# Second attention of a fused two-block kernel: values in columns and four transposes, rotary halves swapped by DMA

**Profile.** The page is one execution under the profiler, slowest core; times in us unless marked ns, Lnnn a source line. Parts: engine busy times, 40 slices in busy tenths (PEclk is TensorE's granted clock), DMA queues, the critical chain, the costliest instruction groups (busy, mean ns, idle before and its releaser), DMA issues.

```text
span 1672.7 us, 26096 instructions
## 1 busy us (share of the span) xinstructions
PE 1644.9 (98%) x10241; PEld 1430.5 (86%) x10241; DVE 1109.2 (66%) x1666; ACT 774.6 (46%) x1292; POOL 191.9 (11%) x193
## 2 busy tenths in 40 slices
PE   7999999999999999999999999999999999999998
PEld 5777687888989989989899887777887899998997
DVE  4888766456757677767768526765455777586773
ACT  3565644223525575525345423554543554253553
POOL 0110210011022011010110231011000200101102
PEclk9999999999999999999999999999999999999999
DMA  9733137356388578464764155222236865537721
GB/s 333 240 131 127 38 99 225 106 159 168 97 218 209 146 164 196 135 143 124 209 159 115 38 145 110 64 60 65 76 100 184 211 159 142 150 80 199 178 87 51
DMA packets 287645, 235.79 MB, mean 141 GB/s; under 512 B 16523, under 2 KB 272455, under 8 KB 287511
## 3 DMA queue, kind: packets, MB, share of 16 engines
q1 hardware_dynamic: 250416, 185.10, 35.3%
q0 software_dynamic: 36752, 48.95, 16.4%
q10 hardware_dynamic: 360, 0.13, 0.0%
HBM read 226.28 MB, written 6.36 MB: 139 GB/s over the span
## 4 chain that ended last, share of the span: by engine, by line
PE 56%; DVE 2%; ACT 1%; DMA 1%; issue 1%; DVEq 0%; ACTq 0%
PE psum L730 10%; PE psum L731 10%; PE psum L732 10%; PE psum L1079 8%; PE psum L1082 8%; PE psum L1081 8%; PE psum L1229 1%; PE psum L1194 1%; PE psum L1249 1%; DMA w_raw<-in_w_out 1%; ACT ring_hi L1682 0%; DVE ring_lo L2271 0%; DVE w_lo L2031 0%; DVE part_raw L2279 0%; PE psum L1167 0%
## 5 line engine op out<-in xcount | busy, mean ns | idle before, releaser
L2271 DVE TENSOR_TENSOR ring_lo<-part_raw,ring_hi 128x1024 fp32r<-128x1024 f32 (+1 forms) x291 | 349.0, 1200 | 166.2 <-ACT ring_hi L1682 165.2
L1682 ACT ACTIVATE ring_hi<-part_raw 128x1024 fp32r<-128x1024 f32 (+1 forms) x291 | 300.5, 1038 | 312.4 <-PE psum L732 211.7
L1079 PE MATMUL psum<-h_hi,ring_hi 128*128 128x256 f32 x928 | 262.9, 283 | 1.8 <-ACT sq L1803 1.8
L1082 PE MATMUL psum<-h_hi,ring_lo 128*128 128x256 f32 x928 | 262.6, 283 | 0.0
L1081 PE MATMUL psum<-h_lo,ring_hi 128*128 128x256 f32 x928 | 262.6, 283 | 0.0
L730 PE MATMUL psum<-hid_hi,ring_hi 128*128 128x512 f32 (+1 forms) x536 | 207.3, 387 | 0.5 <-DVE x_res L2546 0.5
L731 PE MATMUL psum<-hid_lo,ring_hi 128*128 128x512 f32 (+1 forms) x536 | 206.9, 386 | 0.0
L732 PE MATMUL psum<-hid_hi,ring_lo 128*128 128x512 f32 (+1 forms) x536 | 206.8, 386 | 0.0
L1079 PE MATMUL psum<-n_hi,ring_hi 128*128 128x256 f32 x696 | 197.6, 284 | 3.1 <-DVE n_lo L2514 2.4
L1081 PE MATMUL psum<-n_lo,ring_hi 128*128 128x256 f32 x696 | 196.9, 283 | 0.0
L1082 PE MATMUL psum<-n_hi,ring_lo 128*128 128x256 f32 x696 | 196.9, 283 | 0.0
(11 more groups left out here) (332 smaller groups left out, 2828.4 us busy)
## 6 DMA issues: line engine op xcount, KB each, us to landing
part_raw<-in_ffn_w_up SPq DMA_DIRECT2D x66, 512.0 KB, 4.9
part_raw<-in_w_gate_up SPq DMA_DIRECT2D x51, 512.0 KB, 5.4
w_raw<-in_w_in SPq DMA_DIRECT2D x50, 512.0 KB, 3.7
part_raw<-in_ffn_w_gate SPq DMA_DIRECT2D x44, 512.0 KB, 6.3
part_raw<-in_ffn_w_down SPq DMA_DIRECT2D x32, 512.0 KB, 4.9
part_raw<-in_ffn_w_gate POOLq DMA_DIRECT2D x22, 512.0 KB, 7.6
part_raw<-in_ffn_w_up POOLq DMA_DIRECT2D x22, 512.0 KB, 9.8
sq<-in_w_ada SPq DMA_DIRECT2D x20, 512.0 KB, 4.8
```

The source lines that it names most:

```text
L1079: pe.matmul(o, a_hi, b_hi, start=fresh, stop=False, skip_group_check=True)
L1082: last = pe.matmul(o, a_lo, b_hi, start=False, stop=True, skip_group_check=True)
L1682: act.activation(ring_hi[slot][:, 0:n], pool_raw[s_][b][:, 0:n], ACT.Identity).then_inc(f_high, 1)
L2271: dve.tensor_tensor(ring_lo[slot][:, 0:n], raw_[:, 0:n], ring_hi[slot][:, 0:n].bitcast(F32), ALU.subtract).then_inc(f_ready, 1)
```

**Timings so far.**

- median of 3 runs: 1678.75 us (1675.83 to 1683.13)
- profiled execution, its span: 1672.7 us
- PE busy over the span: 98%
- DVE, ACT busy over the span: 66%, 46%
- PE busy from 986.4 to 997.1 us: 10.70 of 10.70 us
- PE busy from 1002.65 to 1028 us: 25.35 of 25.35 us
- PE busy from 1028 to 1060 us, DVE, ACT: 31.23, 24.23, 14.84 of 32.00 us
- ACT, high part of one slab from 1002.94 us on: 1.06 us
- DVE, multiply of 128x512 (eviction, sine, cosine, sum): 0.68 to 0.69 us
- ACT, `vb` out of PSUM in four pieces: 1.15 us
- PE, four transposes of 128x128 at 1035.37 us: 0.53 us to the next matmul
- ACT, table load ahead of the first Exp, at 1022.14 us: 1.28 us
- granted TensorE clock in all of these stretches: 1.00

**Computes.**

```python
def rope(x, pos):
    half = x.shape[-1] // 2
    ...
    x1 = x[..., :half].astype(jnp.float32)
    x2 = x[..., half:].astype(jnp.float32)
    out = jnp.concatenate([x1 * cos - x2 * sin, x2 * cos + x1 * sin], axis=-1)
    return out.astype(x.dtype)
...
    u = rms_norm(h, mix_norm[l])
    z = u @ w_in[l]
    qa, ka, va, qb, kb, vb, ga, gb = jnp.split(z, SPLITS, axis=-1)
    ...
    qb = rope(qb.reshape(B, T, NB_HEADS, HEAD_DIM), pos)
    kb = rope(kb.reshape(B, T, NB_KV_HEADS, HEAD_DIM), pos)
    vb = vb.reshape(B, T, NB_KV_HEADS, HEAD_DIM)
    yb = windowed_gqa_sink(qb, kb, vb, sink_logit[l])
```

**Modification.** The values `vb` are made as the keys are, channels on the partitions; ACT copies them out as `vb_cols`, and after `kb` TensorE turns them with four transposes, from which ACT writes `vb`. The permutation matrix and its five multiplies are gone. For each of `kb` and the four `qb`, ACT issues four DMAs from SBUF to SBUF, 32 partitions by 512 floats each, which write the swapped halves to `swapped`; DVE multiplies that by the sine. In ACT's program the four issues for the keys stand between the splits of slabs 42 and 43, and those for query group c after the split of slab 44 + c - 1 (for c = 0 after slab 43 and the `vb` evictions), each behind a wait for the eviction of what is swapped.

```diff
-            s = S_PROJ2 + 4
-            await_slab(s)
-            b = take("vb")
+            whole("vb", S_PROJ2 + 4)
+            whole("kb", S_PROJ2 + 5)
+            wait_emptied(pe, "vb")
+            b = take("vb_turned")
             for i in range(TT):
-                for k in range(KD):
-                    w = tile(s, k)
-                    last = three(psum[:, b, P * i:P * i + P], h_hi[:, k, P * i:P * i + P], h_lo[:, k, P * i:P * i + P],
-                                 *w, k == 0, k == KD - 1)
-            last.then_inc(w_used, 1)
-
-            def rope_turn(name, src, n):
-
-                pe.wait_ge(turn_landed, 16)
-                pe.wait_ge(roped, n)
-                b = take(name)
-                pe.matmul(psum[:, b, :], turn_m[:, :], src, start=True, stop=True).then_inc(filled[b], 1)
-
-            whole("kb", S_PROJ2 + 5)
+                last = pe.transpose(psum[:, b, P * i:P * i + P], vb_cols[:, P * i:P * i + P], ident[:, :])
+            last.then_inc(filled[b], 1)
             for c in range(4):
                 whole(("qb", c), S_QB + c)
-                if c == 0:
-                    rope_turn("kb_turn", kb[:, :], 1)
-                else:
-                    rope_turn(("qb_turn", c - 1), qb[:, c - 1, :], 1 + 2 * c)
...
-                if t == 3:
-                    rope_turn(("qb_turn", 3), qb[:, 3, :], 9)
...
             b = wait_filled(act, "vb")
-            for i in range(TT):
-                last = act.activation(vb[:, i, :], psum[:, b, P * i:P * i + P], ACT.Identity, scale=rcol[:, 4 + i:5 + i])
-            last.then_inc(emptied[b], 1)
-            for s in range(S_QB, S_QB + 5):
-                split_high(s)
+            act.activation(vb_cols[:, :], psum[:, b, :], ACT.Copy).then_inc(emptied[b], 1)
+
+            def swap_halves(n):
+
+                act.wait_ge(roped, 1 + 2 * n)
+                src = qb[:, n - 1, :] if n else kb[:, :]
+                for r in range(0, P, DH // 2):
+                    to = r + DH // 2 if r % DH == 0 else r - DH // 2
+                    act.dma_start(swapped[to:to + DH // 2, :], src[r:r + DH // 2, :]).then_inc(swap_landed, 16)
+
+            def keep_vb():
+
+                b = wait_filled(act, "vb_turned")
+                for i in range(TT):
+                    last = act.activation(vb[:, i, :], psum[:, b, P * i:P * i + P], ACT.Identity, scale=rcol[:, 4 + i:5 + i])
+                last.then_inc(emptied[b], 1)
+
+            split_high(S_QB)
+            swap_halves(0)
+            split_high(S_QB + 1)
+            keep_vb()
+            for c in range(4):
+                if c:
+                    split_high(S_QB + c + 1)
+                swap_halves(c + 1)
...
-            def embed(name, dst):
-
-                b = wait_filled(dve, name)
-                dve.tensor_tensor(z_t, psum[:, b, :], sin_sb[:, :], ALU.mult).then_inc(emptied[b], 1)
+            def embed(n, dst):
+
+                dve.wait_ge(swap_landed, 16 * 4 * (n + 1))
+                dve.tensor_tensor(z_t, swapped[:, :], sin_sb[:, :], ALU.mult).then_inc(dve_step, 1)
+                steps.n += 1
                 done(dve.tensor_tensor(z_c, dst, cos_sb[:, :], ALU.mult))
-                wait_emptied(dve, name)
                 dve.tensor_tensor(dst, z_t, z_c, ALU.add).then_inc(roped, 1)
```

More of the change, by code:

```diff
@@ L87, in constants @@
     f = p % DH
-    turn = np.zeros((P, P), np.float32)
-    turn[p, np.where(f < DH // 2, p + DH // 2, p - DH // 2)] = 1.0
-    out["k_turn"] = turn
     out["k_dist"] = np.abs(p[:, None] - np.arange(2 * T - P)[None, :] + T - P).astype(np.float32)
@@ L173, in program @@
         ident = place("ident", [P, P])
-        turn_m = place("turn_m", [P, P])
         rows = place("rows", [P, P])
@@ L262, in program @@
         ZA_AT = NEAR_AT + (2 * 2 * 3 * ROWS * 2 * COLS + 2 * ROWS * SPAN + 2 * 10 * P) * BYTES
+        swapped = place("swapped", [P, T], F32, ZA_AT + 2 * size4 + 2 * 2 * 2 * 3 * P * BYTES // 2)
+        vb_cols = place("vb_cols", [P, T], F32, OVER - 2 * T * BYTES - T * BYTES)
         ya_hi = place("ya_hi", [P, 4, T], F32R, BIG2)
@@ L346, in program @@
         rows_landed, x_landed, const_landed = sem("rows_landed"), sem("x_landed"), sem("const_landed")
-        turn_landed = sem("turn_landed")
+        swap_landed = sem("swap_landed")
         wide_landed = [sem(f"wide_landed{n}") for n in range(4)]
@@ L595, in program @@
         plan_slab("kb", 5, S_PROJ2 + 5, (roped, 1))
-        plan("kb_turn", 6)
+        plan("vb_turned", 6)
         for c in range(4):
             plan_slab(("qb", c), 7 if c % 2 == 0 else 5, S_QB + c, (roped, 3 + 2 * c))
-            if c < 3:
-                plan(("qb_turn", c), 4 if c % 2 == 0 else 6)
         plan_slab(("slab", S_MIX2), 6, S_MIX2)
-        plan(("qb_turn", 3), 6)
         for u in range(UN2):
@@ L1231, in _ @@
                     if t == 5:
-                        wait_emptied(pe, "vb")
+                        wait_emptied(pe, "vb_turned")
                     elif t == UN2 // 2 + 5:
@@ L2630, in _ @@
                 split_low(S_QB + c + 1)
[L2631 to L2634, removed]
+                embed(c, qb[:, c - 1, :] if c else kb[:, :])
                 b = wait_filled(dve, ("qb", c))
@@ L2691, in _ @@
                 if t == 4:
-                    embed(("qb_turn", 3), qb[:, 3, :])
+                    embed(4, qb[:, 3, :])
                 if t == UN2:
@@ L2797, in _ @@
                 pool.dma_start(count_sb[c], ins["k_count"][:, c, :]).then_inc(count_landed, 16)
-            pool.dma_start(turn_m[:, :], ins["k_turn"]).then_inc(turn_landed, 16)
             pool.dma_start(rpb_rows, ins["rpb"].unsqueeze(0).to_broadcast([COLS + 1, n_rpb])).then_inc(rpb_copied, 16)
```

**Predicted.** The prediction took TensorE to bound this stretch: 8.9 us less work, minus 4.8 us of stalls from the new ACT and DVE chain, made it 4 to 5 us faster, 1674 us, range 1668 to 1680.

**After the run.** The edit cost 0.57% of the run time.

The changed kernel takes 1688.45 us, median of 7 runs (1684.66 to 1691.3), beside 1678.12 us for the kernel before, median of 7 (1675.47 to 1683.13). The ratio is 1.0057, 95% interval 1.0039 to 1.0074: about 10 us slower. The profiled execution has a span of 1689.5 us. That pair of spans (1672.7 before) lies 16.8 us apart, more than the medians; 4.7 us of it is one wait for a weight slab near the end of the second mixing stage, 6.6 us after and 1.9 before, and the granted clock was 0.52 for some 6 us behind it.

What follows compares the result with a forecast made beforehand.

Steps and rivals of the forecast that it cites:

- The value stage gets 5.1 us shorter, the transposes give 0.65 back: TensorE's value matmuls: 10.66 us before, 5.56 expected as for the keys, 5.1 less; four transposes return about 0.65.
- The five multiplies by the permutation matrix ("turns") cost TensorE 4.4 us: Matrix swaps of keys and four query groups on TensorE: nearly 0.9 us each, 4.4 us saved by removing five.
- A new chain of rounds, 6.8 us each against TensorE's 5.45: Per query group, eviction, ACT's issues, landing and DVE operations were to take about 6.8 us, against 5.45 on TensorE.
- stalls of 1.4, 1.4 and 2 us: TensorE waits before the last query slab, the attention's first slab and the first transposes of probabilities.
- 4.8 us of stalls were put against 8.9 saved: In the stretch from shared values to attention, TensorE's work falls by 8.9 us, of which stalls lose 4.8.
- the issue of a DMA by ACT, put at 0.35 us: After each query eviction ACT issues four DMAs at about 0.35 us each, 1.4 us, before splitting the next slab.
- The stall before the first transposes of probabilities, put at 2 us: Last eviction, ACT's last four issues and perhaps the 1.28 us table load precede the first Exp: about 2 us.
- Every swap lands about 3 us after its last issue: Swap DMAs between SBUF and SBUF: landing about 3 us after the last issue, some 4.1 us after the eviction.
- landings of 6.5 us or more in every round as the rival: Four-piece swaps land so late that rounds take 10 us, four cost 18 against 9 saved: near 1688 us; chance 0.07.

**Why the prediction of a small gain was wrong.**

The prediction was 1674 us, a third of a per cent faster; the kernel took 1688.45 us, 0.57% slower than the kernel before. The main cause: the fourth of the five swaps of halves, that of the third query group, meets another transfer. While its four DMAs of 64 KB were in flight, GpSimd's eight gathers of the first attention's values (1.8 MB) were too; the swap landed up to 14.0 us after its issue instead of 2.0, DVE waited 10.9 us for it, and the last queries, the first Exp and the first transposes of probabilities came that much later: TensorE stood still for 12.4 us. With the gathers alone held back until the swaps had landed, that swap landed in 2.0 us and the kernel took 1675.13 us, ratio 0.9999 to the kernel before instead of 1.0057. So the collision costs about 0.58%, 10 us, the clock's fall behind the long wait included. It lies in the order of the programs: the gathers and the fourth swap both follow the split of slab 45, 2.0 us apart here and 1.9 us with the old value stage put back.

While the swap was on its way (1019.9 to 1035.7 us) the core's 16 DMA engines had no free time: their busy share was 1.08 (1.00 is all of their time), against 0.40 during the third swap and 0.45 during the fourth with the gathers held back. Most of it was the gathers, 79% of the engines' time between 1019 and 1036 us. Where inside an engine a packet of the swap waits, these traces do not show. The Trainium skill, "DMA: Bandwidth & Descriptors", section "Issuing engines are not separate DMA queues", says that DMAs from ScalarE, SyncE and GpSimd run on the same 16 DMA engines and interleave; the trace agrees, with transfers of ACT, SP and GpSimd all landing late in that stretch (medians 12.6, 13.8 and 11.2 us).

Step by step:

- *The value stage gets 5.1 us shorter, the transposes give 0.65 back.* Right. The stage went from 10.66 to 5.44 us and the transposes cost 0.35 us. With the values alone changed, the kernel took 1670.63 us against 1674.91, 4.3 us faster.
- *The five multiplies by the permutation matrix ("turns") cost TensorE 4.4 us.* Not tested alone, but consistent. With the gathers held back TensorE waited 4.2 us for slabs, 2.1 for probabilities and 1.6 for a PSUM bank, 7.9 together where the kernel with the new values and the old matrix waited 0.7, and lost about 1.5 more at the lower clock. Less the 4.4 us of turns that makes 4.3, and the measured difference of the two is 4.5 (1675.13 against 1670.63 us).
- *A new chain of rounds, 6.8 us each against TensorE's 5.45, with stalls of 1.4, 1.4 and 2 us.* Right in kind, too small in size, and this failed as well: 4.8 us of stalls were put against 8.9 saved, but even without the collision nothing was left of the gain (ratio 0.9999). The mis-sized term is the issue of a DMA by ACT, put at 0.35 us from small loads at the kernel's start; it took 0.61, and 2.44 for four. An undisturbed round is the eviction, four issues, the split high, the split low and three multiplies: 7.5 us. The landing, which the prediction had at the end of the round, lay hidden behind the two splits. TensorE waited 2.57, 1.76 and 1.11 us for slabs; in the first of these rounds a single issue took 1.43 us. The stall before the first transposes of probabilities, put at 2 us, was 1.47 with the gathers held back, and the 1.28 us table load did stand in its chain. Splitting before issuing did not help: 1684.06 us (ratio 1.0051) with the gathers as they were, and 1677.49 us (1.0014) with them held back as well, worse than with the gathers held back alone (1675.13 us). With that order the splits no longer cover the landing: DVE waited 4.6 to 4.9 us a round for it, and it took 4.0 to 4.3 us instead of 2.0. What the order is worth with a quick landing was not measured.
- *Every swap lands about 3 us after its last issue.* This is the step that failed, and it cost the 10 us. Undisturbed it took even less, 2.0 us; for the fourth swap it took 9.8 to 14.0. The prediction took one landing time for all rounds and named landings of 6.5 us or more in every round as the rival, with 0.07. It was one round out of five, much later than that; that it gave the rival's time, 1688 us, almost exactly is a coincidence, since four rounds of 10 us did not happen. The kernel before had the gathers at 1020 us, landing in 5.8 to 14.5 us, where the fourth swap was to be put; they were in the list of DMA issues, and a weight load beside them took 13.5 us instead of 3.7. The prediction did not ask what was in flight at each new transfer's place.
- *The clock was left out.* Over the 12.4 us of waiting the granted clock fell from 1.00 to 0.50, and the next attention step passed in 6.86 us instead of 4.38: about 2.5 us of the loss. With the gathers held back it stayed at 1.00 at this place, but was 0.50 for 3.2 us behind a slab wait of 2.83 us, which cost about 1.5.

The Trainium skill's same page, section "Anatomy of one DMA", gives 2.0 us plus size over 436 GB/s for a transfer from GpSimd, an estimate of 2.15 us for 64 KB; ACT's undisturbed swaps landed in 1.9 to 2.1 us here. It is a price for a transfer alone, and no use for the fourth swap.

What the two halves are worth: the values alone gain 4.3 us, the swap by DMA alone loses 12.9 (1687.7 us against 1674.8, ratio 1.0077), and even without the collision the swap by DMA is about 4.5 us worse than the matrix (1675.13 against 1670.63 us): it takes 4.4 us of work off TensorE, but the longer round of ACT and DVE makes TensorE wait and slow down for more than that.

**What to carry to other kernels.**

A short transfer put on a dependent chain is to be priced by what else is in flight where it will stand: list the issues and landings of that stretch in the profile before, bulk transfers of other engines above all, and if one meets it, hold the bulk transfer, which has slack, behind the short one. Swapping partitions by DMA instead of a matmul of 0.9 us trades a cheap step of a busy engine for 2.44 us of issues on an engine that also feeds it, and 3.9 us from the first issue to the last landing; that pays only where the chain has slack. Test the halves of a change apart: here one gained 4.3 us and was hidden by the other.

**What the runs showed of the hardware.**

- ACT needed 0.51 to 0.61 us of its own queue for one DMA of 32 partitions by 2 KB from SBUF to SBUF (in four of the five kernels with swaps a single one took 1.4 to 1.9), against 0.28 to 0.58 for the small loads at the start; four of them held ACT for 2.44 us, longer than splitting a slab (1.06).
- The same 64 KB landed in 1.9 to 2.1 us undisturbed, up to 4.3 us where a 512 KB weight load was issued among the swap's own issues, and in 9 to 14 us beside eight gathers of 224 KB that were issued just before.
- Behind single waits of TensorE of 6.43 and 12.41 us the granted clock was 0.50 (1.2 GHz) for 5 to 6 us. Shorter waits went both ways: behind 2.57 us in the changed kernel and 2.10 us with the gathers held back and the splits ahead of the issues it stayed at 1.00; behind 2.83 us with the gathers held back alone, and behind 1.92 us with the splits moved alone, it was 0.50 for more than 3 us. The length of the wait alone does not tell which.
